# One call's routed experts in a new order, with half of seven low parts made by GpSimd

## The diff under test

- The first expert unit is landed and split in two halves with a semaphore for the first; TensorE makes six gathers instead of four ahead of the first product.
- One quarter of `w_ada` work goes ahead of the visits, and in visit 0 the splits and quarters alternate. The shares of tiles 2 to 4 are made in visit 2 instead of all at the start.
- The squares of the context go from a chain on POOL to ScalarE (visits 4 and 5), and their sum to eight TensorE products (visits 5 and 6). The context rows are spread differently over the visits, with the high and low part of a row a visit behind its scaled form.
- POOL makes columns 1024 to 2047 of the low part of the down units of visits 7 to 13 (`shared_lo`); TensorE and the next load of that raw buffer wait for it too.
- Two scatters go into visits 13 and 14, the split of the second feed-forward unit goes behind the last row sums on VectorE, and the squares, the sum and the rows of the first block's own last norm go behind the second block's rows and to the third feed-forward unit. The region's start moves by 32 bytes.

```diff
+        shared_lo = [down_unit(v) for v in range(7, 14)]
...
-        ROW_BANKS = (6, 7, 0, 1, 6, 7, 2, 3)
-        CONTEXT_ROWS = {9: (0, 1), 10: (1, 2), 11: (2, 3), 12: (3, 4), 13: (4, 5), 14: (5, 7), 15: (7, 8)}
+        ROW_BANKS = (6, 7, 4, 5, 2, 3, 6, 7)
+        CONTEXT_ROWS = {9: (0, 1), 10: (1, 2), 11: (2, 3), 12: (3, 4), 13: (4, 6), 14: (6, 8)}
...
-                q0, q1 = (3 * n, 3 * n + 3) if n < 4 else (n + 8, n + 9) if n < 8 else (0, 0)
-                return [(q // 4, q % 4) for q in range(q0, q1)], {2: 0, 3: 1, 5: 2, 8: 3}.get(n)
+                q0, q1 = (1, 4) if n == 0 else (3 * n + 1, 3 * n + 4) if n < 4 else (n + 9, n + 10) if n < 7 else (0, 0)
+                return [(q // 4, q % 4) for q in range(q0, q1)], {1: 0, 3: 1, 4: 2, 8: 3}.get(n)
...
+                    if before in shared_lo:
+                        sp.wait_ge(lo_pool.sem, shared_lo.index(before) + 1)
+                for n, (dst, src) in enumerate(parts(eighths(u) if M0 <= u < M1 else raw[:, raw_of[u], :])):
+                    sp.dma_start(dst, src).then_inc(ld_first if u == M0 and n < 2 else raw_full[raw_of[u]], 16)
 
             def linear(stg, w, col0=0, units=None, order=None):
...
-                        return [(r[:, m:KD:2, :], of(a[w])[:, 4 * j:4 * j + 4, :]) for m, w in enumerate(("w_expert_gate", "w_expert_up"))]
+                        n = 2 if i == 0 and j == 0 else 4
+                        return [(r[:, 2 * k + m:2 * k + 2 * n:2, :], of(a[w])[:, 4 * j + k:4 * j + k + n, :])
+                                for k in range(0, 4, n) for m, w in enumerate(("w_expert_gate", "w_expert_up"))]
...
+                if u == M0:
+                    act.wait_ge(unit_done.sem, w_prior[u] + 1)
+                    act.wait_ge(ld_first, 32)
+                    nc.scalar.copy(w_view(w_hi, u_hi, u)[:, 0:4, :], raw_view(u)[:, 0:4, :]).then_inc(ev["first_high"], 1)
+                    act.wait_ge(raw_full[raw_of[u]], 32 * raw_count[u] + 32)
+                    nc.scalar.copy(w_view(w_hi, u_hi, u)[:, 4:KD, :], raw_view(u)[:, 4:KD, :]).then_inc(hi_done.sem, 1)
                     return
...
+            ada_load(0, 0, 0)
+            ada_load(0, 0, 1)
...
-                if k in (3, 5, 7):
-                    split_hi(M0 + k // 2 - 1)
+                if k in (4, 6, 7):
+                    split_hi(M0 + (k - 3) // 2)
...
-                    if n == 0 and v:
-                        hidden_high(steps_of(v - 1)[0])
-                if not loads:
+                pair = len(steps_of(v)) > 1
+                if v:
+                    if loads:
+                        ada_load(0, *loads[0])
                     hidden_high(steps_of(v - 1)[0])
-                if v and len(steps_of(v - 1)) > 1:
-                    hidden_high(steps_of(v - 1)[1])
-                if v:
+                    if pair:
+                        ada_load(0, *loads[1])
+                    if len(steps_of(v - 1)) > 1:
+                        hidden_high(steps_of(v - 1)[1])
+                    if v - 1 in CONTEXT_ROWS and v == VISITS - 1:
+                        high_rows("l0a", 0, 0, *CONTEXT_ROWS[v - 1])
...
-                    if i % 2 == 0 and len(loads) == 3:
+                    if pair and i == 2 * v and v:
                         ada_load(0, *loads[2])
+                if v == 0:
+                    ada_load(0, *loads[1])
+                    split_hi(u + 3)
+                    ada_load(0, *loads[2])
                 if v == VISITS - 1:
                     nc.scalar.activation(root_one[:, :], one, ACT.Sqrt)
+                split_hi(u + 4)
+                if v == VISITS - 1:
                     hidden_high(STEPS - 1)
-                split_hi(u + (4 if v else 3))
-                split_hi(u + (5 if v else 4))
+                if v:
+                    split_hi(u + 5)
                 if v in (4, 8, 12):
                     for t in (0, 1) if v == 4 else (v // 4,):
                         tile_high(t)
-                if v == 6:
-                    act.wait_ge(ev["ctx_ms"], 1)
-                    nc.scalar.activation(rstd[:, SEQ:T2], ps[:, 4, SEQ:T2], ACT.Sqrt, bias=eps).then_inc(ev["ctx_root"], 1)
+                if v in (4, 5):
+                    if v == 5:
+                        act.wait_ge(ev["ctx_half"], 1)
+                    for k in range(4 * (v - 4), 4 * (v - 4) + 4):
+                        nc.scalar.activation(square_row(k), h2[:, k, SEQ:T2], ACT.Square).then_inc(ev["ctx_sq"], 1)
                 if v in (6, 7):
                     act.wait_ge(ev["spilled"], 2 * (v - 6) + 1)
                     nc.scalar.copy(xb_hi[:, 4 * (v - 6):4 * (v - 6) + 4, :], ps[:, 6, :].rearrange("p (d t) -> p d t", d=4)
                                    ).then_inc(ev["xb_high"], 1)
+                if v == 7:
+                    act.wait_ge(ev["ctx_ms"], 1)
+                    nc.scalar.activation(rstd[:, SEQ:T2], ps[:, 4, SEQ:T2], ACT.Sqrt, bias=eps).then_inc(ev["ctx_root"], 1)
+                if v - 1 in CONTEXT_ROWS and v < VISITS - 1:
+                    high_rows("l0a", 0, 0, *CONTEXT_ROWS[v - 1])
...
-                nc.scalar.activation(final_square(k), h1[:, k, N_META:T1], ACT.Square, scale=fin_eps[:, k:k + 1]).then_inc(n0["sq"].sem, 1)
-                if k < KD - 1:
-                    nc.scalar.activation(sq_rows[:, k, :], h1[:, k, N_META:T1], ACT.Square).then_inc(e1["sq"].sem, 1)
+                nc.scalar.activation(square_row(k), h1[:, k, N_META:T1], ACT.Square, scale=fin_eps[:, k:k + 1]).then_inc(n0["sq"].sem, 1)
             act.wait_ge(ev["fin_means"], KD)
             nc.scalar.activation(tok_inv[:, 1, :], ps[:, 4:6, 0:1].rearrange("p t o -> p (t o)"), ACT.Sqrt,
                                  bias=eps_sq[:, :]).then_inc(n0["root"].sem, 1)
-            nc.scalar.activation(sq_rows[:, KD - 1, :], h1[:, KD - 1, N_META:T1], ACT.Square).then_inc(e1["sq"].sem, 1)
             high_rows("l0a", 0, 1, 0, KD)
-            act.wait_ge(e1["ms"].sem, e1["ms"].at(1))
-            nc.scalar.activation(rstd[:, 0:SEQ], ps[:, 5, 0:SEQ], ACT.Sqrt, bias=eps).then_inc(e1["root"].sem, 1)
+            for k in range(KD):
+                nc.scalar.activation(sq_rows[:, k, :], h1[:, k, N_META:T1], ACT.Square).then_inc(e1["sq"].sem, 1)
+
+            def first_block_root():
+
+                act.wait_ge(e1["ms"].sem, e1["ms"].at(1))
+                nc.scalar.activation(rstd[:, 0:SEQ], ps[:, 5, 0:SEQ], ACT.Sqrt, bias=eps).then_inc(e1["root"].sem, 1)
...
+                    dve.wait_ge(ev["first_high"], 1)
+                    tt(low[:, 0:4, :], full[:, 0:4, :], high[:, 0:4, :].bitcast(F32), ALU.subtract).then_inc(ev["first_low"], 1)
+                    dve.wait_ge(hi_done.sem, u + 1)
+                    tt(low[:, 4:KD, :], full[:, 4:KD, :], high[:, 4:KD, :].bitcast(F32), ALU.subtract).then_inc(lo_done.sem, 1)
+                    return
                 dve.wait_ge(hi_done.sem, u + 1)
-                low, full, high = w_view(w_lo, u_lo, u), raw_view(u), w_view(w_hi, u_hi, u)
+                if u in shared_lo:
+                    low, full, high = low[:, 0:4, :], full[:, 0:4, :], high[:, 0:4, :]
...
+            tile_low(4)
             split_lo(M0)
-            tile_low(4)
             tile_low(5)
+            ada_quarter(0, 0)
+            tile_low(6)
             split_lo(M0 + 1)
-            tile_low(6)
             tile_low(7)
+            split_lo(M0 + 2)
...
+            shares_of(0, 2, 1)
             for v in range(VISITS):
                 work, complete = ada_at("moe", v)
                 pair, u = len(steps_of(v)) > 1, gate_unit(v)
+                if v == 3:
+                    shares_of(2, TILES, 2)
                 if v:
                     for i in steps_of(v - 1):
                         hidden_low(i)
                     if pair:
                         ada_quarter(*work[0])
                     split_lo(u + 3)
+                    if v - 1 in CONTEXT_ROWS and v == VISITS - 1:
+                        for k in range(*CONTEXT_ROWS[v - 1]):
+                            low_row("l0a", 0, 0, k)
                 for i in steps_of(v):
                     gated(i)
                     if complete is not None and i == steps_of(v)[0]:
                         ada_out(complete)
-                    if pair and i % 2 == 0:
-                        ada_quarter(*work[1 if v else 0])
+                    if pair and v and i == 2 * v:
+                        ada_quarter(*work[1])
+                if v == 0:
+                    ada_quarter(*work[0])
+                    split_lo(u + 3)
+                    ada_quarter(*work[1])
                 if v == VISITS - 1:
                     hidden_low(STEPS - 1)
-                split_lo(u + (4 if v else 3))
-                for c, quarter in work[2 if pair and v else 1 if pair else 0:]:
-                    ada_quarter(c, quarter)
-                split_lo(u + (5 if v else 4))
+                split_lo(u + 4)
+                if work:
+                    ada_quarter(*work[-1])
```

(138 more changed lines are left out.)

22 lines of the change are left out of this document (6 added, 16 removed).

## The computation

```python
def hier_moe(x, w_rg, b_rg, w_re, b_re, w_gate, w_up, w_down):
    ...
    weights = p_g * top_p                      # one group, then 2 of its 4 experts
    ...
    for e in range(N_EXPERTS):                 # 16 experts, hidden width 256
        h = jax.nn.silu(xt @ w_gate[e]) * (xt @ w_up[e])
        y = y + combine[:, e:e + 1] * (h @ w_down[e]).astype(f32)
    return y.reshape(B, L, D).astype(x.dtype)

def first_block(...):
    ...
        h = h + hier_moe(rmsnorm(h, norm_ffn_w[l]), ...)
    return rmsnorm(h, final_norm_w)[:, N_META:]

def second_block(x, c, ctx, c_ctx, w_ada, ...):
    ...
        mod_x = (jax.nn.silu(c) @ w_ada[l] + b_ada[l])[:, None, :]
        mod_c = jax.nn.silu(c_ctx) @ w_ada[l] + b_ada[l]
        ...
        h = h + 0.5 * g1 * _swiglu(_modulate(_rms_norm(h, norm_ffn1[l]), sh1, sc1), ...)
        hc = hc + 0.5 * cg1 * _swiglu(_modulate(_rms_norm(hc, norm_ffn1[l]), csh1, csc1), ...)
```

## Baseline

| | before |
|---|---|
| time, median of 3 (lowest to highest) | 2219.78 us (2217.41 to 2222.1) |
| the profiled execution's own time | 2221.2 us |
| its span | 2219.4 us |
| TensorE busy | 2128.4 us (96%) |
| VectorE busy | 1354.7 us (61%) |
| ScalarE busy | 772.0 us (35%) |
| GpSimd busy | 438.2 us (20%) |
| DMA moved | 314.93 MB, mean 142 GB/s |

### Its profile

The page is one execution under the profiler, slowest core; times in us unless marked ns, Lnnn a source line. Parts: engine busy times, 40 slices in busy tenths (PEclk is TensorE's granted clock), DMA queues, the critical chain, the costliest instruction groups (busy, mean ns, idle before and its releaser), DMA issues.

```text
span 2219.4 us, 29248 instructions
## 1 busy us (share of the span) xinstructions
PE 2128.4 (96%) x11957; PEld 1805.3 (81%) x11957; DVE 1354.7 (61%) x1765; ACT 772.0 (35%) x1078; POOL 438.2 (20%) x212
## 2 busy tenths in 40 slices
PE   7987988999999999999999999999999998899998
PEld 7976776888888898758888888888888887679998
DVE  5657878587773258786677772256654236765444
ACT  4343456422222232463322222232222223354443
POOL 0010120122221101252122220112221111143432
PEclk9998989999999999999999999999999999999999
DMA  5227779365653336202456643346654336205664
GB/s 165 95 70 250 254 233 302 88 181 170 189 168 88 94 122 177 76 1 83 129 174 184 180 138 92 103 122 180 185 179 121 92 95 170 76 1 152 178 168 149
DMA packets 415003, 314.93 MB, mean 142 GB/s; under 512 B 27519, under 2 KB 373510, under 8 KB 414870
## 3 DMA queue, kind: packets, MB, share of 16 engines
q1 hardware_dynamic: 375312, 237.43, 36.8%
q10 hardware_dynamic: 39558, 75.64, 10.6%
HBM read 311.97 MB, written 1.05 MB: 141 GB/s over the span
## 4 chain that ended last, share of the span: by engine, by line
PE 83%; DVE 9%; ACT 3%; DMA 1%; issue 1%; POOL 1%; SPq 1%; DVEq 0%; ACTq 0%
PE ps L2060 23%; PE ps L2062 22%; PE ps L2061 22%; DVE w_lo L1194 3%; PE ps L2242 2%; PE ps L2053 2%; ACT w_hi L724 2%; PE ps L2859 1%; PE ps L2821 1%; PE ps L2605 1%; PE ps L2606 1%; PE ps L2607 1%; DVE st L1892 1%; DMA raw<-in_w_in 1%; SPq L693 1%
## 5 line engine op out<-in xcount | busy, mean ns | idle before, releaser
L2060 PE MATMUL ps<-u_hi,w_hi 128*128 128x512 f32 (+2 forms) x2112 | 742.9, 352 | 16.5 <-DVE u_lo L1285 6.4
L2062 PE MATMUL ps<-u_hi,w_lo 128*128 128x512 f32 (+2 forms) x2112 | 731.7, 346 | 0.0
L2061 PE MATMUL ps<-u_lo,w_hi 128*128 128x512 f32 (+2 forms) x2112 | 731.5, 346 | 0.0
L1194 DVE TENSOR_TENSOR w_lo<-raw,w_hi 128x2048 fp32r<-128x2048 f32 (+1 forms) x215 | 452.6, 2107 | 303.4 <-ACT w_hi L724 303.3
L724 ACT CAST w_hi<-raw 128x2048 fp32r<-128x2048 f32 (+1 forms) x215 | 374.6, 1744 | 465.2 <-PE ps L2062 402.2
L2060 PEld LDWEIGHTS ps<-u_hi,w_hi 128*128 128x128 f32 x2112 | 403.1, 191 | 69.1 <-DVE w_lo L1194 9.0
L2062 PEld LDWEIGHTS ps<-u_hi,w_lo 128*128 128x128 f32 x2112 | 403.0, 191 | 48.9
L2061 PEld LDWEIGHTS ps<-u_lo,w_hi 128*128 128x128 f32 x2112 | 403.2, 191 | 46.9
L1974 POOL TENSOR_TENSOR hf_lo<-tmp_b,hf_hi 128x512 fp32r<-128x512 f32 (+1 forms) x88 | 240.7, 2735 | 702.4 <-ACT hf_hi L864 702.4
L1213 DVE SCALAR_TENSOR_TENSOR ada_acc<-ada_w,sc_c,ada_acc 128x512 f32<-128x512 f32 x420 | 319.8, 819 | 7.6 <-DMA ada_w<-in_w_ada 1.7
L2060 PE MATMUL ps<-hf_hi,w_hi 128*128 128x512 f32 (+1 forms) x770 | 270.5, 351 | 0.3 <-POOL hf_lo L1974 0.2
(11 more groups left out here) (402 smaller groups left out, 2167.1 us busy)
## 6 DMA issues: line engine op xcount, KB each, us to landing
ada_w<-in_w_ada ACTq DMA_DIRECT2D x144, 512.0 KB, 4.0
raw<-in_w_ffn_gate SPq DMA_DIRECT2D x88, 512.0 KB, 4.0
raw<-in_w_ffn_up SPq DMA_DIRECT2D x88, 512.0 KB, 5.3
raw<-in_w_in SPq DMA_DIRECT2D x52, 512.0 KB, 4.9
raw<-in_w_ffn_down SPq DMA_DIRECT2D x64, 384.0 KB, 3.4
raw<-in_w_ffn_down SPq DMA_DIRECT2D x64, 320.0 KB, 4.0
raw<-in_w_expert_down SPq DMA_DIRECT2D x26, 512.0 KB, 4.6
raw<-in_w_expert_gate SPq DMA_DIRECT2D x25, 512.0 KB, 4.4
```

The source lines that it names most:

```text
L1194: tt(low, full, high.bitcast(F32), ALU.subtract).then_inc(lo_done.sem, 1)
L2060: mm(acc, w1, m_hi, start=(first and i == 0), stop=False)
L2061: mm(acc, w1, m_lo, start=False, stop=False)
L2062: ins = mm(acc, w2, m_hi, start=False, stop=(last and i == n - 1))
```

## Measured

Change in run time: -1.1%.

| | before | after |
|---|---|---|
| time, median | 2220.2 us (2217.41 to 2222.1, 4 runs) | 2196.72 us (2194.74 to 2197.52, 4 runs) |
| ratio | | 0.9894, 95% interval 0.9877 to 0.9911 |
| span of the profiled execution | 2219.4 us | 2195.2 us |
| TensorE busy | 2128.4 us | 2116.4 us |
| VectorE busy | 1354.7 us | 1352.2 us |

The kernel became 23.5 us faster. One slip in the text ahead of the prediction: there are 16 visits (0 to 15), not 17.

The account below looks back on a forecast made before the run. The prediction took TensorE, held up in five places of the routed experts, as the engine to feed; 23 us summed, less 3 us for gains given back to transfers or VectorE, gave 2200 us, range 2190 to 2212.

Parts of the forecast that it names:

- The opening: Start of the routed experts: landing and splitting the first half alone, with two gathers ahead, shortens TensorE's 5.06 us wait; 3 us.
- Visit 1: Experts' visit 1: a split between the w_ada accumulations and twelve share matmuls moved recover part of TensorE's 8.46 us wait; 6 us.
- The context's mean: Experts' stage: squares on ScalarE and TensorE remove TensorE's 6.3 us wait for POOL's chain, clock kept up; 6 us.
- The late visits: Late expert visits of about 10.2 us: the lent half relieves VectorE, but transfers leave little to gain; 3 us.
- Both reasons of the prediction: Late visits: the lent half takes 1.1 us off VectorE; DMA share 0.90 at 307 GB/s leaves little.
- The tail: Experts' last tile: one split behind the row sums, half the squares off ScalarE's paced row, two scatters earlier; 5 us.
- The strongest way to the other side: Seven visits: POOL's half unit takes some 5.7 us, raw buffers free late, transfers behind, 2228 us; slower had chance 0.03.

## Afterwards

### Why the total came out while steps of it did not

The prediction was 2200 us, from a sum of 23 us over five places less 3 us; 2196.72 us were measured, 23.5 us less than before. The sum came out partly by luck: one large term was missing from it and others were mis-sized, and these errors cancelled. With the missing term taken out of the kernel it took 2202.85 us, which lies in the stated range too.

**The main cause.** Two edits carry most of it, and each was taken back or made by itself. The squares of the context, taken from POOL's chain and given to ScalarE and TensorE: with them put back on POOL the changed kernel took 2208.35 us, 11.6 us more, with a stop of TensorE of 6.35 us and a granted clock of 0.76 around it; 8.9 us of this stand in the visits that the edit touches, and 2.4 us in a stage that it doesn't touch. And the 32 bytes by which the region of the hidden tiles moved: that shift alone took the old kernel from 2220.35 to 2210.72 us, 9.6 us less; without the shift the changed kernel took 2202.85 us, 6.1 us more. The rest, 2 to 6 us by these times, is the net of the opening's gain and what visits 1 to 5 gave back, and of the late visits and the tail; it was read from the traces and not isolated one by one.

**The missing term: the shift.** The prediction gave it no price and said that the later stages only shift with the experts' end. They did not: the lead grew from 15.7 us at the end of the first feed-forward's up stage (680 us of the old trace) to 25.7 us, by 3.3, 2.9 and 4.0 us across three down stages. The products on the hidden tiles went from one per 0.233 us to one per 0.227 us, at the same granted clock of 1.00. The fourth down stage, whose products have 256 columns, gained nothing: from the last low part of a hidden tile to the end it is 71.5 us now and was 70.0. And the first feed-forward's up stage, which now holds the squares of the first block's last norm, became 1.0 us longer (243.0 against 242.0 us).

**The opening: 3 us forecast, 5.9 us measured.** From the first gather to the end of visit 0's products it is 20.8 us now and was 26.7. The half unit and the two gathers shortened the stop from 5.06 to 1.28 us, as said; the prediction left out that the old stop was followed by products at half pace (the granted clock was 0.87 over that stretch and is 1.00 now). Behind it, eight share products instead of twenty stand before visit 1 (0.95 against 2.29 us).

**Visit 1: 6 us forecast, 1 us measured. This step failed.** The stop went from 8.46 to 7.49 us. The prediction saw eight accumulations of `w_ada` between two splits and took their order for the cause; it did note that VectorE was busy 17.59 of 20 us there, and still took 6 us of it. But after the change VectorE is busy 13.63 of the 14 us up to the end of that stop, and three quarters of `w_ada` and two splits still stand before the hidden tile's low part. With the low parts put ahead of that work the stop fell to 0.20 us, and stops of 4.66 and 2.88 us came in visits 1 and 2, 7.74 us in all against 7.49. So the traces make VectorE's sum of work the bound there, more than its order; one other order was tried. The lead of 7.2 us at visit 0 (counted from the gather) was 4.7 us at visit 1 and 1.3 us at visit 5. In visit 1 the 16 thin products (of one column each) that sum one `w_ada` chunk had moved up from visit 2 to right behind the stop, and took 3.41 us at a granted clock of 0.54 (196 to 206 us), where they had taken 1.84 us at full clock. Visit 4, to which the next chunk's sum moved from visit 5, lost 3.4 us; 2.8 of them are the half clock behind its 1.8 us stop. The same stop was followed by the full clock when the kernel ran without the 32-byte shift, and when the low parts were put ahead, so these 2.8 us may not be the order's. The 3 us that the prediction took off for such losses were too little: 5.9 us in visits 1 to 5, and 1.8 us in visit 15.

**The context's mean: 6 us forecast, about 9 us measured.** With the squares back on POOL visits 5 to 7 were 8.9 us longer; against the old kernel they are 10.2 us shorter. The mechanism was right and the size was off: the stop was priced, and the slow products behind it too low. The old kernel had 23.64 of 30 us busy at a granted clock of 0.83 in the stretch from 272 to 302 us; the new one is busy 30.00 of 30 at 1.00 in a like stretch.

**The late visits: 3 us forecast, 4.3 us measured (visits 7 to 14: 78.0 to 73.7 us), but for other reasons.** Both reasons of the prediction fell. The lent half is worth nothing: with VectorE making all of it again the kernel took 2193.63 us and those visits 72.9 us; from visit 8 to visit 14 it was 59.4 us, against 60.1 to 60.5 us in five kernels that had the lent half. POOL needed 3.44 us for it, not the 5.7 us that were worked out from a smaller form, and no transfer fell behind; but while POOL subtracts, the operation with two SBUF inputs that VectorE starts next takes 2.63 us instead of 0.48 in four of the seven visits, 2.15 us lost for 1.06 us saved. The Trainium skill (GPSIMD Engine Reference, 1. Specifications) has POOL's SBUF interfaces shared with VectorE, in contention with VectorE's instructions that have two SBUF inputs; this trace agrees, 2.63 against 0.48 us, while operations with one input in PSUM kept their pace (1.28 us for the same two subtractions beside POOL in visit 8 and without it in the old kernel). VectorE's own half of the split, with two SBUF inputs too but started 0.05 us ahead of POOL's, kept its pace as well, 1.22 to 1.23 us. And the transfers were not at their limit: 307 GB/s was what the old order asked for, 354 GB/s came over 20 us of the late visits in the kernel without the lent half, and 367 GB/s over 20 us of the opening in the changed kernel (165 to 185 us). The Trainium skill (DMA: Bandwidth & Descriptors, Specifications) gives a limit of about 358 GB/s from HBM per core; the 367 GB/s lie above it, so in this case it was no ceiling. What shortened these visits may be the spreading of the context rows: before, ScalarE stood 16.7 us in visits 9 to 13 waiting for VectorE's scaled rows at the end of VectorE's queue, ahead of its next split; now it waits for none. No run isolated this, and it is at most a part: TensorE's stops from visit 8 to visit 14 went from 5.5 to 4.7 us, while the stretch became 3.4 us shorter (63.5 to 60.1 us).

```profile
ACT u_hi L850 <- DVE tmp_a L1277: 16.7, 5, 3.6
```

That is the old kernel's row in the waits of ScalarE, 330 to 385 us (us in total, times, longest); the new kernel has no such row in its late visits (320 to 375 us).

**The tail: 5 us forecast, 2 to 4 us measured.** From the hidden product of the last visit to the first hidden tile of the feed-forward it is 36.5 us and was 40.3. But visit 15 itself became 1.8 us longer (12.3 against 10.5 us), with a new stop of 2.44 us for its hidden product.

**The strongest way to the other side** (POOL slow, raw buffers late, transfers behind, 2228 us) did not come: POOL's half cost VectorE's time, and no transfer fell behind.

### What to carry to other kernels

Before work is lent to POOL, look at what VectorE does in those microseconds: here an operation with two SBUF inputs, started while POOL subtracted, ended only behind POOL's, and the loan was repaid twice over. A stop of the bounding engine behind a full queue may only move when the queue is reordered; sum the queue's work up to the stop first. Before a difference of 3 us between two kernels is put down to an edit, look whether the granted clock differs somewhere that the edit doesn't touch. And when an edit moves buffers, time the move alone: a sum that comes out is no proof of its terms.

### What the runs showed of the hardware that was not expected

- A 32-byte shift of a float32 operand's tile in SBUF changed the pace of 128 x 512 matmuls from one per 0.233 us to one per 0.227 us, at a granted clock of 1.00, and the whole kernel by 6.1 to 9.6 us. With the region and the weight tiles at multiples of 64 bytes the pace was 0.2325 us; the rule behind it is not known.
- VectorE's 128 x 256 operation with two SBUF inputs took 2.63 us when started while POOL subtracted, and 0.48 us without; it ended 0.3 us behind POOL's instruction each time. VectorE's subtraction that started 0.05 us ahead of POOL's kept its pace (1.23 us for 1024 columns).
- A stop of 5.06 us was followed by products 0.43 us apart (half clock, 1.2 GHz), and one of 1.28 us by products at full pace at once, 0.23 us apart. Behind one and the same stop of 1.8 us, with the same 16 thin products next, the products came 0.43 us apart in the changed kernel and 0.23 us apart in the same kernel without the 32-byte shift.
- Transfers of weights from HBM ran at 367 GB/s over 20 us in the changed kernel's opening.
